# Modulation rows computed inside attention and state-space stages, one fused stage for output projection and second norm

## The diff under test

- The modulation chunks 8 to 23 (gt1, sh2, sc2, gt2) are computed as single rows. `csb` holds silu(c) in bfloat16, a product has one column of it as weights, and the result is one row of 512 on one partition. VectorE adds the bias row, and SP stores the row to DRAM (`modd`). The weights have one buffer, `wbig`, of 2 MB.
- Eight rows are computed in attention, at steps 35, 39, ... 63 (`MOD_STEP`), and eight in the state-space stage, one in each round between `u_proj(ct + 1)` and `y_all(ct)`. The load of the next chunk stands in POOL's program behind a wait for the products of the one before (`mod_load`).
- To make room, wkq has three buffers, wv and one of the first norm's weight buffers are wbig, and CAst, G, T01, rotc and rots have one buffer each; the waits for them go from `ct - 1` to `ct`.
- w_out has four buffers, loaded in the GLU stage behind w_glu.
- The stages 5 to 8 become one. It runs token tile by token tile with four column blocks each, with three bank pairs, two tA and two tB. x comes in tiles into three buffers and is stored to `x1d` after each tile; the second norm of a tile is done among the products of the next. gt1, sh2 and sc2 are broadcast from `modd` at its start, gt2 in the last stage. The first two pairs of w_gate and w_up are loaded at its start.
- There are six stages and five barriers.

```diff
+        phw = ExitStack()
+        wbig = sb("wbig", [128, KT, 512], BF16, phw)
+        mrow = sb("mrow", [128, 2, 512], F32, phw)
+        modd = nc.dram_tensor("modd", [1, 16 * 512], F32).ap()
+        g_wm, g_mm, g_ev, g_st = (sem("g_" + n) for n in ("wm", "mm", "ev", "st"))
+        g_bm = [sem("g_bm%d" % i) for i in range(2)]
+        def mod_bias(sp, n):
+            if n >= 2:
+                sp.wait_ge(g_st, 16 * (n - 1))
+            sp.dma_start(out=mrow[0:1, n % 2, :], in_=b_mod[0:1, (8 + n) * 512:(9 + n) * 512]).then_inc(g_bm[n % 2], 16)
+        def mod_store(sp, n):
+            sp.wait_ge(g_ev, n + 1)
+            sp.dma_start(out=modd[0:1, n * 512:(n + 1) * 512], in_=mrow[0:1, n % 2, :]).then_inc(g_st, 16)
+        def mod_load(pool, n):
+            if n > 0:
+                pool.wait_ge(g_mm, n)
+            pool.dma_start(out=wbig[:], in_=wmv[:, :, (8 + n) * 512:(9 + n) * 512]).then_inc(g_wm, 16)
+        def mod_products(pe, n, bank, turn=None):
+            pe.wait_ge(g_wm, 16 * (n + 1))
+            for kt in range(KT):
+                mm = pe.matmul(ps[bank][0:1, :], lhsT=csb[:, kt:kt + 1], rhs=wbig[:, kt, :], start=(kt == 0), stop=(kt == KT - 1))
+                if kt == 0 and turn is not None:
+                    mm.then_inc(turn, 1)
+            mm.then_inc(g_mm, 1)
+        def mod_row(dve, n, bank):
+            dve.wait_ge(g_mm, n + 1)
+            dve.wait_ge(g_bm[n % 2], 16 * (n // 2 + 1))
+            dve.tensor_tensor(out=mrow[0:1, n % 2, :], in0=ps[bank][0:1, :], in1=mrow[0:1, n % 2, :], op=ALU.add).then_inc(g_ev, 1)
...
-            wkq = [sb("wkq%d" % i, [128, KT, 128], BF16, ph) for i in range(4)]
+            wkq = [sb("wkq%d" % i, [128, KT, 128], BF16, ph) for i in range(3)]
...
+        MOD_STEP = {s: (s - 35) // 4 for s in range(35, 64, 4)}
...
+            mod_bias(sp, 0)
+            mod_bias(sp, 1)
+            for n in range(8):
+                mod_store(sp, n)
+                mod_bias(sp, n + 2)
...
-                    it = 2 * h + (2 if i == 0 else 3) + 1
-                    if 4 <= it < 16:
-                        pool.wait_ge(a_proj, chunk_no((it - 4) // 2, 3 if it % 2 == 0 else 5) + 1)
+                    it = 2 * h + (2 if i == 0 else 3)
+                    if 3 <= it < 16:
+                        pool.wait_ge(a_proj, chunk_no((it - 3) // 2, 3 if it % 2 == 1 else 5) + 1)
...
+                if s == 33:
+                    pool.wait_ge(a_proj, turn_no["v", 1, 15] + 1)
+                    mod_load(pool, 0)
+                if s in MOD_STEP and MOD_STEP[s] < 7:
+                    mod_load(pool, MOD_STEP[s] + 1)
...
+                if s in MOD_STEP:
+                    mod_row(dve, MOD_STEP[s], turn_no["mod", MOD_STEP[s], 0] % 2)
...
+                elif kind == "mod":
+                    pe.wait_ge(g_ev, a + 1)
...
+                    n = turn_no["mod", MOD_STEP[s], 0]
+                    bank_free(n)
+                    mod_products(pe, MOD_STEP[s], n % 2, a_proj)
...
-            CAst = [sb("CAst%d" % i, [128, 8, 272], BF16, ph) for i in range(2)]
+            CAst = sb("CAst", [128, 8, 272], BF16, ph)
             GAb = [sb("GAb%d" % i, [128, 4, 256], BF16, ph) for i in range(2)]
-            G = [sb("Gst%d" % i, [128, 4, 2, 2, 128], BF16, ph) for i in range(2)]
+            G = sb("Gst", [128, 4, 2, 2, 128], BF16, ph)
             Kb = sb("Kb", [16, 8, 256], BF16, ph)
-            T01 = [sb("T01_%d" % i, [128, 8, 256], BF16, ph) for i in range(2)]
-            rotc = [sb("rotc%d" % i, [128, 512], F32, ph) for i in range(2)]
-            rots = [sb("rots%d" % i, [128, 512], F32, ph) for i in range(2)]
+            T01 = sb("T01", [128, 8, 256], BF16, ph)
+            rotc = sb("rotc", [128, 512], F32, ph)
...
-                if ct >= 2:
-                    sp.wait_ge(m_y, ct - 1)
+                if ct > 0:
+                    sp.wait_ge(m_y, ct)
...
+                mod_store(sp, 8 + ct)
+                if ct < 6:
+                    mod_bias(sp, 10 + ct)
...
+            mod_load(pool, 8)
...
                     load(ct + 2)
+                if ct < 7:
+                    mod_load(pool, 9 + ct)
...
+                mod_row(dve, 8 + ct, 0)
...
                 v_in(ct)
                 if ct < 7:
                     u_proj(ct + 1)
+                    pe.wait_ge(m_uT, 2 * (4 * (ct + 1) + 3))
+                else:
+                    pe.wait_ge(g_ev, 15)
+                mod_products(pe, 8 + ct, 0)
                 y_all(ct)
                 if ct < 7:
...
+        def g_wgl(pool):
+            pool.dma_start(out=wgl, in_=w_glu.rearrange("(kt p) n -> p kt n", p=128)).then_inc(s_wgl, 16)
         def g_gps(pool):
-            pool.dma_start(out=wgl, in_=w_glu.rearrange("(kt p) n -> p kt n", p=128)).then_inc(s_wgl, 16)
+            g_wgl(pool)
+            for dc in range(4):
+                pool.dma_start(out=wo[dc][:], in_=wov[:, :, dc * 512:(dc + 1) * 512]).then_inc(o_wo, 16)
...
+            wo = [wbig] + [sb("wo%d" % i, [128, KT, 512], BF16, ph) for i in range(1, 4)]
...
+        def f_load(pool, w):
+            for mat, wv_ in ((0, wgv), (1, wuv)):
+                pool.dma_start(out=wslot(w, mat), in_=wv_[:, :, w * 256:(w + 1) * 256]).then_inc(f_w[w % NSLOT], 16)
...
+        def o_sp(sp):
+            for dst, row in ((gt1, 0), (sh2, 1), (G2, 2)):
+                sp.dma_start(out=dst[:], in_=modd[0:1, 2048 * row:2048 * row + 2048].partition_broadcast(128)).then_inc(o_mod, 16)
+            sp.dma_start(out=gf, in_=g_ffn[0:1, :].partition_broadcast(128)).then_inc(o_mod, 16)
+            def x_in(tt):
+                for q in range(4):
+                    sp.dma_start(out=xt2[tt % 3][32 * q:32 * q + 32, :], in_=rows_of_tile(xb[1024:2048, :], tt, q)).then_inc(o_x[tt % 3], 16)
+            for tt in range(3):
+                x_in(tt)
+            for tt in range(8):
+                sp.wait_ge(o_add, 4 * tt + 4)
+                sp.dma_start(out=x1d[:, :, tt, :], in_=xt2[tt % 3].rearrange("p (c d) -> p c d", d=512)).then_inc(n_spill, 16)
+                if tt < 5:
+                    sp.wait_ge(n_spill, 16 * (tt + 1))
+                    sp.wait_ge(n_sq, tt + 1)
+                    sp.wait_ge(n_hf, tt + 1)
+                    x_in(tt + 3)
+        def o_gps(pool):
+            for w in range(2):
+                f_load(pool, w)
+            for n in range(32):
+                tt, dc = n // 4, n % 4
+                if dc == 0:
+                    pool.wait_ge(o_x[tt % 3], 64 * (tt // 3 + 1))
+                pool.wait_ge(o_gt, n + 1)
+                xs = xt2[tt % 3][:, dc * 512:(dc + 1) * 512]
+                pool.tensor_tensor(out=xs, in0=xs, in1=tB[n % 2], op=ALU.add).then_inc(o_add, 1)
...
+            for tt in range(8):
+                for dc in range(4):
+                    scaled(4 * tt + dc)
+                    if tt > 0 and dc == 0:
+                        square(tt - 1)
+                    if tt > 0 and dc == 1:
+                        root(tt - 1)
+                    if tt > 1 and dc == 2:
+                        h_out(tt - 2)
...
+            dve.scalar_tensor_tensor(out=G2[:], in0=G2[:], scalar=1.0, in1=gf, op0=ALU.add, op1=ALU.mult).then_inc(n_g2, 1)
+            def products(n):
+                tt, dc = n // 4, n % 4
+                t = tB[n % 2]
+                dve.wait_ge(o_A, n + 1)
+                dve.wait_ge(o_tA, n + 1)
+                if n >= 2:
+                    dve.wait_ge(o_add, n - 1)
+                dve.scalar_tensor_tensor(out=t, in0=ps[2 * (n % 3) + 1], scalar=rsq[:, 8 + tt:9 + tt], in1=tA[n % 2], op0=ALU.mult, op1=ALU.add).then_inc(o_tB, 1)
+                dve.wait_ge(o_tB, n + 1)
+                dve.tensor_tensor(out=t, in0=t, in1=gt1[:, dc * 512:(dc + 1) * 512], op=ALU.mult).then_inc(o_gt, 1)
+            def mean(tt):
...
+            for tt in range(8):
+                for dc in range(4):
+                    products(4 * tt + dc)
+                    if tt > 0:
+                        if dc == 0:
+                            mean(tt - 1)
+                        elif dc == 1:
+                            scale2(tt - 1)
+                        elif dc == 2:
+                            shift2(tt - 1)
...
+                tt, dc = n // 4, n % 4
                 if tt == 0:
+                    pe.wait_ge(o_wo, 16 * (dc + 1))
+                for half, freed, done in ((0, o_tA, o_S), (1, o_tB, o_A)):
+                    if n >= 3:
+                        pe.wait_ge(freed, n - 2)
                     for ct in range(8 * half, 8 * half + 8):
+                        mm = pe.matmul(ps[2 * (n % 3) + half], lhsT=yT[:, ct, tt * 128:(tt + 1) * 128], rhs=wo[dc][:, ct, :],
                                        start=(ct % 8 == 0), stop=(ct % 8 == 7))
+                    mm.then_inc(done, 1)
+                if dc == 3 and tt > 0:
+                    h_turn(tt - 1)
+            h_turn(7)
...
         def f_gps(pool):
             pool.wait_ge(n_spill, 128)
```

(28 more changed lines are left out.)

326 lines of the change are left out of this document (105 added, 221 removed).

## The program it belongs to

```python
mod = (silu(c) @ w_mod + b_mod)[:, None, :]          # c: (4, 2048), w_mod: (2048, 6 * 2048)
sh1, sc1, gt1, sh2, sc2, gt2 = split(mod, 6)
h = rmsnorm(x, g_mix) * (1 + sc1) + sh1
u, q, k, v = split(h @ w_in, ...)
y_ssm = s5_mixer(u, ...)                              # with a GLU, w_glu (1024, 1024)
y_att = dilated_attention(q, k, v, positions)         # 8 heads of 128
y = concat([rmsnorm(y_ssm, g_ssm_out), rmsnorm(y_att, g_attn_out)])
x = x + gt1 * (y @ w_out)                             # w_out: (2048, 2048)
h = rmsnorm(x, g_ffn) * (1 + sc2) + sh2
x = x + gt2 * ((silu(h @ w_gate) * (h @ w_up)) @ w_down)   # inner width 5632
return rmsnorm(x, g_final)
```

## The kernel as it stood

| what | value |
|---|---|
| median of 3 runs | 2858.5 us |
| lowest, highest | 2840.77, 3004.12 us |
| time of the profiled execution | 2845.73 us |
| its span on the slowest core (core 0) | 2843.8 us |
| spans of the cores | 2806.2 to 2843.8 us |
| mean granted TensorE clock of the cores | 0.810 to 0.819 |
| TensorE matmul busy | 1880.1 us (66%) |
| VectorE busy | 866.5 us (30%) |
| ScalarE busy | 604.4 us (21%) |
| POOL busy | 525.0 us (18%) |
| the chain that ended last | PE 47%, DMA 16%, DVE 16%, issue 7%, ACT 7%, POOL 4% |

### Its profile

One profiled execution on the slowest core, in us unless ns is written; L12 is line 12 of the kernel. 1 busy time (PEld: TensorE's weight loads), 2 busy tenths in 40 slices (PEclk: granted clock), 3 DMA queues, 4 the chain that ended last, 5 costly groups with the idle time before them and its releaser, 6 DMA issues.

```text
span 2843.8 us, 27881 instructions; the slowest of 8 cores (2806.2 to 2843.8 us)
## 1 busy us (share of the span) xinstructions
PE 1880.1 (66%) x10000; PEld 897.3 (32%) x10000; DVE 866.5 (30%) x1308; ACT 604.4 (21%) x1007; POOL 525.0 (18%) x488
## 2 busy tenths in 40 slices
PE   2321187788875355535329434139999999999998
PEld 0111133444443122222114211114444444444443
DVE  0044555561554677742004100421100100100003
ACT  0033224552454233324001000310000000000002
POOL 0000102220222465522003100010000000013330
PEclk8655598889885677767669766569999999999999
DMA  9922524220202233221883699378564646275445
GB/s 149 161 89 89 96 41 53 23 24 8 42 1 18 38 62 63 57 65 39 132 169 60 93 154 152 133 85 113 77 83 66 89 62 94 89 126 79 74 72 124
DMA packets 293750, 230.61 MB, mean 81 GB/s; under 512 B 90992, under 2 KB 273776, under 8 KB 289648
## 3 DMA queue, kind: packets, MB, share of 16 engines
q0 software_dynamic: 226544, 146.81, 38.1%
q1 hardware_dynamic: 67072, 82.03, 10.9%
HBM read 345.59 MB, written 23.07 MB: 130 GB/s over the span
## 4 chain that ended last, share of the span: by engine, by line
PE 47%; DMA 16%; DVE 16%; issue 7%; ACT 7%; POOL 4%; SPq 2%; DVEq 0%; POOLq 0%; ACTq 0%
PE ps L1554 21%; PE ps L1558 10%; DMA g_wm<-w_mod 7%; DMA wm<-w_mod 4%; PE ps L1326 4%; PE ps L569 3%; PE ps L1232 2%; PE ps L579 2%; POOL mul L786 1%; DVE ps L531 1%; DVE CAst L973 1%; DVE ps L532 1%; DVE CAst L972 1%; POOL spare L370 1%; DVE hf L229 1%
## 5 line engine op out<-in xcount | busy, mean ns | idle before, releaser
L1554 PE MATMUL ps<-yT,hT 128*128 128x512 bf16 x2816 | 609.3, 380 | 23.1 <-DMA hT<-w_up 23.1
L1554 PEld LDWEIGHTS ps<-yT,hT 128*128 128x128 bf16 x2816 | 275.8, 98 | 356.4 <-issue 25.2
L1558 PE MATMUL ps<-yT,actT 128*128 128x512 bf16 x1248 | 279.6, 386 | 10.7 <-DMA yT<-w_down 10.7
L1508 DVE TENSOR_TENSOR actT<-ps,sg 128x512 bf16<-128x512 f32 x88 | 60.8, 691 | 574.6 <-PE ps L1554 574.6
L1232 PE MATMUL ps<-g_wm,g_csr 128*128 128x512 bf16 x256 | 93.3, 545 | 169.9 <-DMA g_wm<-w_mod 169.9
L579 PE MATMUL ps<-hT,wkq 128*128 128x512 bf16 x768 | 184.6, 397 | 7.8 <-DVE spare L506 7.8
L1558 PEld LDWEIGHTS ps<-yT,actT 128*128 128x128 bf16 x1248 | 123.0, 99 | 165.0 <-issue 22.2
L1486 ACT ACTIVATE sg<-ps 128x512 f32<-128x512 f32 x88 | 52.5, 597 | 547.7 <-PE ps L1554 547.7
L1326 PE MATMUL ps<-wo,yT 128*128 128x512 bf16 x512 | 112.6, 384 | 56.9 <-DMA wo<-w_out 56.9
L1050 PE MATMUL ps<-hT,wu 128*128 128x512 bf16 x512 | 122.1, 403 | 27.2 <-ACT uT L815 17.0
L569 PE MATMUL ps<-wv,hT 128*128 128x512 bf16 x512 | 116.8, 392 | 31.2 <-DMA wv<-w_in 27.4
(11 more groups left out here) (277 smaller groups left out, 2439.2 us busy)
## 6 DMA issues: line engine op xcount, KB each, us to landing
g_wm<-w_mod POOLq DMA_DIRECT2D x16, 2048.0 KB, 24.0
hT<-w_gate POOLq DMA_DIRECT2D x22, 1024.0 KB, 9.4
hT<-w_up POOLq DMA_DIRECT2D x22, 1024.0 KB, 13.6
yT<-w_down POOLq DMA_DIRECT2D x39, 512.0 KB, 10.9
wm<-w_mod POOLq DMA_DIRECT2D x8, 2048.0 KB, 26.1
xt<-xb SPq DMA_DIRECT2D x16, 1024.0 KB, 4.5
wkq<-w_in POOLq DMA_DIRECT2D x16, 512.0 KB, 7.0
hT<-xb SPq DMA_DIRECT2D x32, 256.0 KB, 14.4
```

The lines of the kernel that those rows point to most:

```text
L1508: dve.tensor_tensor(out=actT[:, f, hc * 512:(hc + 1) * 512], in0=ps[4 + n % 4], in1=sg[n % 2][:], op=ALU.mult).then_inc(f_act, 1)
L1554: mm = pe.matmul(ps[bank], lhsT=wt[:, kt, f2 * 128:(f2 + 1) * 128], rhs=h2T[:, kt, tsl], start=(kt == 0), stop=(kt == KT - 1))
L1558: return pe.matmul(ps[tt], lhsT=actT[:, 4 * fb + fi, tt * 128:(tt + 1) * 128], rhs=wdslot(11 * dc + fb)[:, fi, :], start=(fb == 0 and fi = ...
```

## A guess before measuring

Nine barrier-separated stages add up, each with its own bounding engine or wait. -388.9 + 2 + 114.5 + 5 + 1 + 26 = -240 us takes the profiled 2845.7 to 2606 us; range 2565 to 2665.

## On the chip

The edit saved 9.9% of the run time.

The changed kernel takes 2563.24 us as the median of its runs, the profiled one 2563.12 us with a span of 2561.5 us (core 3), beside 2854.81 us for the kernel before on the same chip. The ratio is **0.9006, interval 0.8972 to 0.9040**: 9.9% faster. The forecast was 2606 us. Ratios compare only executions in which no die ran at a lower granted clock than the other; a kernel with fewer than two of them has no ratio.

What follows compares the result with a forecast made beforehand.

Steps and rivals of the forecast that it cites:

- State-space rounds, +114.5: Seven state-space rounds grow from 36.24 to 52.6 us each, as POOL's products queue behind its load's wait: 114.5 us lost.
- POOL's start to v_in: Part of a state-space round, from POOL's first product to the next tile's v_in on TensorE: 30.4 us.
- Attention, +26: Attention stage with eight modulation products, some waiting for their weights: 26 us lost, bounds 19 to 45.
- L: Time for one 2 MB load of w_mod in attention: taken as 17 us, between 14.1 and 22.1.
- Step 35: First modulation product in attention: TensorE waits for load 0, then 6 us of products; 13 us lost (10 to 18).
- Steps 59 and 63: Last two modulation products in attention: load 7 lands at about 902 against 897, products take 5; 10 us lost.
- Start of the state-space stage, +5: Small parameter transfers on SP's queue beside a 2 MB load more: 5 us lost (0 to 12).
- Single buffers, 0: CAst, Toeplitz, G and rotation tables lose their second buffer in the state-space stage: costs nothing here.
- the first rival: Modulation products hide in the state-space stage, only CAst's wait stays, 7 x 5 us: 2527 us in all; chance 7%.
- Fused stage, -388.9: Output projection, second norm and first weights take 165.7 us instead of 554.6: 388.9 us saved.
- w_out, single rows, wkq's third buffer, gated layer: w_out loads cost 2 us in GLU, last row and store 1, third K/Q buffer nothing; gated layer 0.
- equal turns in the queues: Fused stage's start: DMA engines alternate between queues per packet, so broadcasts land near 40 us, sum 11 us longer.

Runs made afterwards that it cites:

- The run with seven rows: The changed kernel without attention's row product at step 35, last 512 columns of gt2 not computed; ratio 0.9000, attention 593.0 us (median).

## Looking back

### Why the prediction came out as it did

The largest cost was put in its right place, with the wait that causes it. What V's transfer adds in attention and what VectorE adds in the fused stage was not seen. The sum was 43 us too high, and the range ended 1.8 us too early: its low end took the bounds of 98 and 19 us for the two paying stages, and both were passed. Step by step:

- **State-space rounds, +114.5: missed.** Measured 83.0, below the bound of 98. The wait, its place and what is queued behind it were right, as moving it shows. Too large was the term "POOL's start to v_in": 30.4, measured 26.55. The prediction took it from the first round of the kernel before, "where nothing ran ahead either". That is true of the start of that round, not of its end: POOL had no wait there and ran on beside VectorE's last sums. The last four took 5.2 us from 982.46 on, and 3.0 after the change; the first eight products took 10.61 then, beside VectorE's rotation tables, and 9.03 now. These are 2.2 + 1.6 = 3.8 of the 3.85 us that were too many. The projection, 15.48 forecast, was 14.96 in the first round and 14.5 in the next. The low bound had allowed for "sums that overlap a little better" and was still too narrow: a wait that stops an engine also takes away what that engine costs its neighbours. 31 of the 43 us are here.
- **Attention, +26: too high.** Measured 11.5 on the slowest cores and 14.6 by the medians, below the low bound of 19. L is 14.6 us, not 17. Step 35 has 13.2 us, forecast 13, but of other parts: 3.3 of V's longer wait, 3.75 for w_mod, 6.1 of products. Counted from the scores of step 32 to those of step 36, it is 11.6 us more than before (mean of the eight cores). The run with seven rows gives back 7.0 of it. Steps 39 to 55, forecast at 3, cost 2.9 on the slowest cores and 4.2 in the mean of the eight. Steps 59 and 63, forecast at 10, cost 1.1 and 3.7: with L of 14.6 load 7 is 1.3 to 4.6 us late. And the stage up to step 32, which the prediction left as it was, is 4.6 us shorter on the slowest cores and 2.9 in the mean; no run gives the reason.
- **Start of the state-space stage, +5: too low.** Measured 10.9 to 12, at the upper bound of 12. The mechanism, a 2 MB load beside transfers of small parameters, was right.
- **Single buffers, 0: right; the 5 us a round for CAst's alone: wrong,** and with it the price of the first rival.
- **Fused stage, -388.9: within 3 to 4 us, by luck, as errors cancel.** TensorE went on at 21.6 us, not 32.3 (the prediction's own terms, 29, 2.3 and 0.75, give 32.05): the broadcasts landed at 18.4, forecast 29, below even the bound of 20. The 11.2 us of the row behind this forecast begin with some 2.5 us in which no byte moved, and the prediction scaled them up with the bytes. The six turns of the norm ahead of the last pair were put at 2.4 us each, 1.2 of wait and 1.2 of transposes; the wait alone is 2.4 (3.0 in the first), and between the pairs on both sides of it a turn takes 3.25 us (4.7 in the first): 20.9 instead of 14.4. Nothing is waited for the first x tile. The last pair ended at 146.1, forecast 149.7, and the tail, which begins with the seventh wait, took 16.7 of 16. "TensorE stays the bound" was true only with the transposes later; as ordered, VectorE's shift is in the chain of every tile, and the prediction had named DVE as a releaser among its signs of being wrong.
- **w_out, single rows, wkq's third buffer, gated layer:** +2.6 and -0.7 us for the GLU stage and the gated layer by the medians, against +2 and 0: right within the spread of cores. No DMA wait is left at the gated layer's start, and undoing the early loads costs 22 us.

What was said of equal turns in the queues would have put the broadcasts near 40 us; they came at 18.4. The count of packets shows why (DMA queues in the fused stage, core 3, 1457 to 1478 us, with work in both: packets, MB, share of 16 engines):

```profile
q1 hardware_dynamic: 829, 5.28, 90.1%
q0 software_dynamic: 821, 0.42, 17.0%
```

SP's queue moved 829 packets and POOL's 821, turn by turn, but over 6 KB in each of SP's against 0.5 KB in POOL's. The Trainium skill (DMA: Bandwidth & Descriptors, Queues, rings and completion order) states turns per packet. The trace agrees with that; the reading of it as equal bytes was the error. At the start of the state-space stage it is the other way round (same view, 939 to 945 us, core 3):

```profile
q0 software_dynamic: 1098, 1.05, 111.7%
q1 hardware_dynamic: 1057, 0.07, 26.3%
```

(The share adds up the times of all packets, and passes 100% where they overlap.) The turns are equal again, but SP's parameters go in packets of some 64 bytes and POOL's load in packets of almost 1 KB, and here SP's transfer is what suffers: 21.3 us instead of 9.5. No run changed the size of a packet, so this cause is read from the counts and not tested; that the load is what delays the parameters is shown by the run with the load behind the first tile's products.

The rule of the Trainium skill on POOL's descriptors (SBUF — State Buffer, SBUF: two separate sides), weighed in the prediction, would have made L 22.1 us in attention. It is 14.6 to 14.9 us there, with VectorE busy in half of the stage (313.28 of 599.70 us). These loads do not show it.

### What to carry to other kernels

A wait costs what is queued behind it. Before costing a moved load by its bytes, look at the place of its wait in the queue: here the same load cost 83 us in seven rounds in front of sixteen products and nothing in them behind the products. When a wait stops an engine, take the durations of its neighbours from rows in which that engine rests; and when two queues share the DMA engines, ask which one has the smaller packets.

### What the runs showed of the hardware

- VectorE's sum of two SBUF operands takes 0.72 us alone and 1.47 to 1.52 beside POOL's products. In the fused stage the scaling of a norm tile takes 3.31 us beside POOL's additions and 2.35 in the last tile, where POOL rests (L1421, core 3; 2.35 in the earlier trace rows). The shift behind it stays at 2.29 us, and there POOL's addition, which starts 0.2 us later, takes 3.19 instead of 1.27. The operation with one operand in PSUM (L1404) takes 0.75 us with POOL beside it and without. The Trainium skill (SBUF — State Buffer, Who interferes with whom) says that only the port pair shared by VectorE and POOL contends. The trace agrees; this is the cost that went when POOL waited, and came back when it did not.
- Loads on POOL's queue beside SP's transfers: four of 1 MB cost 1.1 us on 4 MB of broadcasts, one of 2 MB cost 3.5 us on V's 1.8 MB, and one of 2 MB cost 12 us on 1.1 MB of small parameters.
- A modulation row takes 3.61 us of TensorE at a granted clock of 1.00, and 6.13 at 0.58, which is how the row at step 35 ran after 8.32 and 3.75 us of waiting. In rounds of 36.2 us none of it is seen.
